# The long convolution of a mixing block runs longer beside the matrix products, and its norm moves behind a later chunk

### Which function is being tuned?

```python
proj = u @ w_in
xr, gr, conf_in, gate_a, gate_b = jnp.split(proj, IN_SPLITS, axis=-1)

xr = causal_depthwise_conv(xr, rnn_conv_w, rnn_conv_b)          # 4 taps
hr = rg_lru(xr, rglru_w_r, rglru_b_r, rglru_w_i, rglru_b_i, rglru_lambda)
ya = (hr * jax.nn.gelu(gr)) @ rnn_w_proj

glu = conf_in[..., :D_CONV] * jax.nn.sigmoid(conf_in[..., D_CONV:])
hb = causal_depthwise_conv(glu, conf_dw_w, conf_dw_b)           # 31 taps
hb = jax.nn.silu(layer_norm(hb, conf_ln_g, conf_ln_b))
yb = hb @ conf_w_proj

merged = jax.nn.sigmoid(gate_a) * ya + jax.nn.sigmoid(gate_b) * yb
out = merged @ mix_w_out
```

### Which lines change?

The chunk order becomes conf, xr, ga (first two), recurrent projection, ga (last two), gb1 (first half of gb), gr, ya, gb2 (second half), yb, mix. The convolution's products and taps are handed out in smaller portions up to the time of ya. Its mean stands before the last chunk of gr, its other statistics before the last chunk of ya. The first gate comes back from DRAM in pairs of tiles through a small buffer; the second half of the other gate stays on the chip. GpSimd's list is as before but for one count: 95 additions, the running sum for the norm, 25 additions, the sums of squares.

```diff
@@ gpsimd
             conv_sums(95, 120)
-            pool.wait_ge(s["sgb_store"], 128)
+            pool.wait_ge(s["sgb_store"], 96)
             pool.wait_ge(s["conv31p"], 120)
             ln_squares_sum(1, 1, 7)
@@ scalar
                 if i:
-                    conv_products(7)
+                    conv_products(6)
                 hi_step("conf", i, 2, 1)
                 conv_products(7)
...
-                conv_products(7)
+                conv_products(6)
...
-            for n in range(4):
-                gate("gb", sgb_dram, n)
-                conv_products(7 if n < 3 else 1)
+            gate("ga", sga_dram, 0)
+            conv_products(6)
+            gate("ga", sga_dram, 1)
+            conv_products(3)
...
-            gate("ga", sga_dram, 0)
+            gate("ga", sga_dram, 2)
             for f in range(KT):
                 act.wait_ge(s["bt_step"], 2 * f + 2)
                 A(TB[:, f], TB[:, f], ACT.Sqrt).then_inc(s["rnn_sqrt"], 1)
-            for n in range(1, 4):
-                gate("ga", sga_dram, n)
-                conv_products(7)
+            gate("ga", sga_dram, 3)
+            conv_products(3)
+            for n in range(2):
+                gate("gb1", sgb_dram, n)
+                conv_products(6)
             for n in range(4):
                 act.wait_ge(s["mm"], CB["gr"] + n + 1)
...
                 A(YH[:, 2 * n:2 * n + 2], XC[:, 2 * n:2 * n + 2], ACT.Copy).then_inc(s["yh_ready"], 2)
-                if n == 1:
-                    act.wait_ge(s["conv31p"], 120)
-                    ln_squares(1, HB, 0, 6)
-                if n == 2:
-                    ln_squares(1, HB, 6, 8)
+                if n < 3:
+                    conv_products(6)
             hi_step("gr", 1, 2, 1)
...
+            def gate_pair(n):
+
+                if n:
+                    act.wait_ge(free[(n - 1) % 2], UB["ya"] + (n - 1) // 2 + 1)
+                else:
+                    act.wait_ge(s["sgb_store"], 96)
+                act.dma_start(SGA[:], sga_dram[:, 2 * n:2 * n + 2]).then_inc(s["sg_load"], 16)
+
+            gate_pair(0)
+            conv_products(12)
...
             hi_step("ya", 0, 2, 0)
+            gate_pair(1)
+            act.wait_ge(s["conv31p"], 120)
+            ln_squares(1, HB, 0, 8)
+            hi_step("ya", 0, 2, 1)
+            gate_pair(2)
+            A(EPSC[:, 5:6], EPSC[:, 1:2], ACT.Ln)
+            hi_step("ya", 1, 2, 0)
+            gate_pair(3)
+            ln_mean_square(1)
+            ln_root(1)
+            for f in range(KT):
                 conf_silu(f)
                 if f:
                     conf_hi(f - 1)
...
@@ vector
-            for n in range(4):
-                lo_step("gb", n // 2, 2, n % 2)
-                conv_taps(8)
+            lo_step("ga", 0, 2, 0)
+            conv_taps(8)
+            lo_step("ga", 0, 2, 1)
+            conv_taps(4)
...
@@ tensor
-            gemm_chunk("ga", 0, 0, UH, UL)
-            gemm_chunk("ga", 0, 1, UH, UL)
+            gemm_chunk("ga", 1, 0, UH, UL)
+            gemm_chunk("ga", 1, 1, UH, UL)
+            gemm_chunk("gb1", 0, 0, UH, UL)
+            gemm_chunk("gb1", 0, 1, UH, UL)
+            gemm_chunk("gr", 0, 0, UH, UL)
+            gemm_chunk("gr", 0, 1, UH, UL)
+            gemm_chunk("gr", 1, 0, UH, UL)
             pe.wait_ge(s["r_ready"], KT)
             pe.wait_ge(s["i_ready"], KT)
             ln_shift(1)
-            gemm_chunk("ga", 1, 0, UH, UL)
-            gemm_chunk("ga", 1, 1, UH, UL)
-            gemm("gr", 2, UH, UL)
-            ln_stats(1, HB, 7)
+            gemm_chunk("gr", 1, 1, UH, UL)
             gemm_chunk("ya", 0, 0, YH, YL, ready=lambda k: (s["yl_ready"], k + 1))
             gemm_chunk("ya", 0, 1, YH, YL)
             gemm_chunk("ya", 1, 0, YH, YL)
+            ln_stats(1, HB, 7)
             gemm_chunk("ya", 1, 1, YH, YL)
+            gemm_chunk("gb2", 0, 0, UH, UL)
+            gemm_chunk("gb2", 0, 1, UH, UL)
             gemm_after("yb", 2, CHI, CLO, lambda k: (s["yl_ready"], 8 + k + 1))
```

More of the change, by code:

```diff
@@ L58 @@
 ROPE_STEPS = 11
-PHASES = [("ffn1", 22, 11), ("down1", 16, 4), ("wka", 2, 1), ("conf", 8, 4), ("xr", 4, 2), ("gb", 4, 2), ("ga", 4, 2), ("gr", 4, 2),
-          ("ya", 4, 2), ("yb", 4, 2), ("mix", 4, 2), ("wkb", 2, 1),
+PHASES = [("ffn1", 22, 11), ("down1", 16, 4), ("wka", 2, 1), ("conf", 8, 4), ("xr", 4, 2), ("ga", 4, 2), ("gb1", 2, 1), ("gr", 4, 2),
+          ("ya", 4, 2), ("gb2", 2, 1), ("yb", 4, 2), ("mix", 4, 2), ("wkb", 2, 1),
           ("ffn2", 22, 11), ("down2", 16, 4), ("wv", 4, 2), ("u", 4, 2), ("v", 4, 2), ("gs5", 4, 2),
@@ L140, in build_program @@
         G = at("gelu_gate", T0 + 12, [P, 2, L])
-        SGA = at("sig_gate_a", 64, [P, KT, L])
+        SGA = at("sig_gate_a", T0 + 12, [P, 2, L])
         SGB = at("sig_gate_b", H0 + 49, [P, KT, L])
         CHI = at("conf_hi", H0, [P, KT, L], F32R)
-        CLO = at("conf_lo", T0, [P, KT, L], F32R)
+        CLO = at("conf_lo", H0 + 65, [P, KT, L], F32R)
         UT = at("u_f32", T0, [P, 2, L])
@@ L387, in _ @@
             sp.dma_start(WRI[:, KT:2 * KT], I["rglru_w_i"].rearrange("h d e -> d h e")).then_inc(s["wri_load"], 16)
-            simple("gb", I["w_in"], 5 * D)
             simple("ga", I["w_in"], 4 * D)
+            simple("gb1", I["w_in"], 5 * D)
             simple("gr", I["w_in"], D)
             simple("ya", I["rnn_w_proj"])
+            simple("gb2", I["w_in"], 5 * D + 512)
             simple("yb", I["conf_w_proj"])
@@ L804, in _ @@
                 A(XR[:, 2 * n:2 * n + 2, 8:8 + L], PS[:, 2 * (n % 2):2 * (n % 2) + 2], ACT.Copy).then_inc(free[n % 2], 1)
-                conv_products(7)
+                conv_products(6)
             def gate(ph, dram, n):
                 hi_step(ph, n // 2, 2, n % 2)
-                m = (4 if ph == "ga" else 0) + n
+                m = (0 if ph == "ga" else 4) + n
                 j = n % 2
@@ L848, in _ @@
                     hi_step("gr", n // 2, 2, n % 2)
-                if n == 0:
-                    conv_products(4)
                 act.wait_ge(s["yf_ready"], n + 1)
                 A(YH[:, 2 * n:2 * n + 2], XC[:, 2 * n:2 * n + 2], ACT.Copy).then_inc(s["yh_ready"], 2)
-                if n == 1:
-                    act.wait_ge(s["conv31p"], 120)
-                    ln_squares(1, HB, 0, 6)
-                if n == 2:
-                    ln_squares(1, HB, 6, 8)
-            hi_step("gr", 1, 2, 1)
[L859 to L865, removed]
+                if n < 3:
+                    conv_products(6)
+            hi_step("gr", 1, 2, 1)
+            def gate_pair(n):
[6 more added lines that the diff above has]
+            conv_products(12)
             def conf_hi(f):
@@ L875, in _ @@
             hi_step("ya", 0, 2, 0)
-            for f in range(4):
+            gate_pair(1)
[9 more added lines that the diff above has]
+            for f in range(KT):
                 conf_silu(f)
@@ L879, in _ @@
                     conf_hi(f - 1)
[L880 to L887, removed]
             conf_hi(7)
             hi_step("ya", 1, 2, 1)
-            act.wait_ge(s["mm"], CB["yb"])
-            act.dma_start(SGB[:], sgb_dram).then_inc(s["sg_load"], 16)
+            act.wait_ge(free[1], UB["ya"] + 2)
+            act.wait_ge(s["sg_load"], 64)
+            act.wait_ge(s["mm"], CB["gb2"])
+            act.dma_start(SGB[:, 0:4], sgb_dram[:, 0:4]).then_inc(s["sg_load"], 16)
+            for j in range(2):
+                hi_step("gb2", 0, 2, j)
+                act.wait_ge(s["mm"], CB["gb2"] + j + 1)
+                A(SGB[:, 4 + 2 * j:6 + 2 * j], PS[:, 2 * j:2 * j + 2], ACT.Sigmoid).then_inc(free[j], 1)
             with act.Fori(0, 2) as i:
@@ L1560, in _ @@
                 conv_taps(1)
-            conv_taps(8)
+            conv_taps(5)
             for f in range(KT):
+                if f == 5:
+                    lo_step("ga", 1, 2, 0)
                 if f >= 2:
@@ L1578, in scan @@
                 V.tensor_tensor_scan(XC[:, f], RA[:, f], TB[:, f], 0.0, ALU.mult, ALU.add).then_inc(s["scan_done"], 1)
-            lo_step("ga", 0, 2, 0)
             for f in range(4):
                 scan(f)
[L1583 to L1588, removed]
-            lo_step("ga", 1, 2, 1)
-            conv_taps(8)
+            lo_step("ga", 1, 2, 1)
+            for f in range(4, KT):
+                scan(f)
+            for n in range(2):
+                lo_step("gb1", 0, 2, n)
+                conv_taps(4)
             for n in range(4):
@@ L1597, in _ @@
                     lo_step("gr", n // 2, 2, n % 2)
-                if n == 0:
-                    ln_shift(1, HB, 0, 6)
                 dve.wait_ge(s["yh_ready"], 2 * n + 2)
                 V.tensor_tensor(YL[:, 2 * n:2 * n + 2], xp, YH[:, 2 * n:2 * n + 2].bitcast(F32), ALU.subtract).then_inc(s["yl_ready"], 2)
[L1602 to L1605, removed]
+                if n < 3:
+                    conv_taps(5)
             lo_step("gr", 1, 2, 1)
+            conv_taps(8)
+            ln_shift(1, HB, 0, 6)
```

(26 more changed lines are left out.)

### Where does the old version spend its time?

The page is one execution under the profiler, slowest core; times in us unless marked ns, Lnnn a source line. Parts: engine busy times, 40 slices in busy tenths (PEclk is TensorE's granted clock), DMA queues, the critical chain, the costliest instruction groups (busy, mean ns, idle before and its releaser), DMA issues.

```text
span 1901.3 us, 22976 instructions
## 1 busy us (share of the span) xinstructions
PE 1826.0 (96%) x8904; PEld 1490.6 (78%) x8904; DVE 1065.3 (56%) x1092; ACT 817.8 (43%) x864; POOL 499.1 (26%) x644
## 2 busy tenths in 40 slices
PE   4999999999998999999999999989999999989998
PEld 3888888877886677787888888877998767877867
DVE  6565566567887996446323333369552536555452
ACT  3223223257666856227433432274232557323351
POOL 0411111033999391001000000050105994201100
PEclk8999999999999999999999999999999999999999
DMA  8566656553233233343322323355823322542411
GB/s 316 171 183 189 188 176 190 160 203 122 88 112 121 78 111 133 133 155 100 107 92 89 110 63 102 101 167 182 166 90 128 108 67 93 144 155 89 144 45 44
DMA packets 204213, 247.82 MB, mean 130 GB/s; under 512 B 5899, under 2 KB 184875, under 8 KB 202091
## 3 DMA queue, kind: packets, MB, share of 16 engines
q1 hardware_dynamic: 185643, 171.27, 28.3%
q0 software_dynamic: 13472, 51.42, 9.7%
q10 hardware_dynamic: 5024, 24.12, 3.4%
HBM read 227.39 MB, written 19.40 MB: 130 GB/s over the span
## 4 chain that ended last, share of the span: by engine, by line
PE 75%; POOL 9%; DVE 6%; ACT 4%; issue 3%; DMA 2%; SPq 1%; ACTq 0%; POOLq 0%; DVEq 0%
PE ps L2309 23%; PE ps L2112 20%; PE ps L2178 11%; POOL conv_out L488 8%; PE ps L2448 2%; PE ps L2489 2%; PE ps L2644 2%; PE ps L2142 2%; DVE w_lo L1223 2%; PE ps L2562 1%; ACT w_hi L605 1%; DMA w_raw<-in_ffn_w_gate 1%; PE ps L2477 1%; PE ps L2498 1%; PE ps L2544 1%
## 5 line engine op out<-in xcount | busy, mean ns | idle before, releaser
L1223 DVE TENSOR_TENSOR w_lo<-w_raw,w_hi 128x2048 fp32r<-128x2048 f32 x158 | 370.0, 2342 | 514.4 <-ACT w_hi L605 512.2
L605 ACT ACTIVATE w_hi<-w_raw 128x2048 fp32r<-128x2048 f32 x156 | 298.4, 1913 | 640.9 <-PE ps L2309 232.4
L2112 PE MATMUL ps<-u_hi,w_hi 128*128 128x512 f32 x656 | 260.3, 397 | 9.3 <-DVE w_lo L1223 9.3
L2112 PE MATMUL ps<-u_lo,w_hi 128*128 128x512 f32 x656 | 256.9, 392 | 0.0
L2112 PE MATMUL ps<-u_hi,w_lo 128*128 128x512 f32 x656 | 256.9, 392 | 0.0
L2309 PE MATMUL ps<-u_hi,w_hi 128*128 128x512 f32 x656 | 256.3, 391 | 0.0
L2309 PE MATMUL ps<-u_hi,w_lo 128*128 128x512 f32 x656 | 255.4, 389 | 0.0
L2309 PE MATMUL ps<-u_lo,w_hi 128*128 128x512 f32 x656 | 255.3, 389 | 0.0
L488 POOL TENSOR_TENSOR conv_out<-conv_out,conv_tap 128x512 f32<-128x512 f32 x120 | 195.2, 1627 | 77.9 <-ACT conv_tap L786 60.8
L2112 PEld LDWEIGHTS ps<-u_hi,w_hi 128*128 128x128 f32 x656 | 124.2, 189 | 38.3 <-DVE w_lo L1223 6.6
L2112 PEld LDWEIGHTS ps<-u_lo,w_hi 128*128 128x128 f32 x656 | 124.3, 190 | 26.3 <-issue 1.0
(11 more groups left out here) (507 smaller groups left out, 3285.3 us busy)
## 6 DMA issues: line engine op xcount, KB each, us to landing
w_raw<-in_w_in SPq DMA_DIRECT2D x44, 1024.0 KB, 5.2
ada_raw<-in_ada_w POOLq DMA_DIRECT2D x56, 512.0 KB, 4.7
w_raw<-in_ffn_w_gate SPq DMA_DIRECT2D x22, 1024.0 KB, 5.4
w_raw<-in_ffn_w_up SPq DMA_DIRECT2D x22, 1024.0 KB, 5.3
w_raw<-in_ffn_w_down SPq DMA_DIRECT2D x32, 704.0 KB, 4.6
ada_first<-in_ada_w SPq DMA_DIRECT2D x8, 1024.0 KB, 14.4
w_raw<-in_w_out SPq DMA_DIRECT2D x8, 1024.0 KB, 5.1
w_raw<-in_xa_wk SPq DMA_DIRECT2D x4, 1024.0 KB, 5.1
```

The costliest lines, as they stand in the source:

```text
L605: A(WHI[:, slot], WRAW[:, slot], ACT.Copy).then_inc(s["w_hi"], 1)
L1223: V.tensor_tensor(WLO[:, slot], WRAW[:, slot], WHI[:, slot].bitcast(F32), ALU.subtract).then_inc(s["w_lo"], 1)
L2112: ins = M(PS[:, 2 * j + t, 0:n], w[:, j, at_:at_ + P], a[:, k, 0:n], start=(k == 0 and q == 0), stop=(k == KT - 1 and q == 2))
```

### How long did it take before?

| what | before |
|---|---|
| median of 3 executions | 1905.66 us (1904.5 to 1906.13) |
| the profiled execution, its own time | 1903.11 us |
| its span | 1901.3 us |
| TensorE busy | 1826.0 us (96%) |
| VectorE, ScalarE, GpSimd busy | 1065.3, 817.8, 499.1 us |
| four chunks in a row (192 matmuls) in the chain of waits | 43.55 us |
| TensorE busy and mean granted clock, 600 to 640 us | 29.89 us, 0.91 |
| the same, 640 to 680 us | 39.92 us, 1.00 |
| the same, 680 to 720 us | 35.52 us, 0.91 |

### Faster or slower?

Run time went up by 0.83%.

The changed kernel takes 1923.74 us (median of 4, 1922.15 to 1924.24) beside 1905.89 us for the kernel before on the same chip: ratio 1.0083, 95% interval 1.007 to 1.0096. It is slower, by about 16 us by the ratio.

The account below looks back on a forecast made before the run. TensorE was taken as nearly always busy around the change, so only its remaining waits could be won. 1905.7 - 11 (waits won) + 5.5 (new late wait, net) = about 1900 us, range 1889 to 1911.

Parts of the forecast that it names:

- the recurrent projection would get shorter by about 6 us: Recurrent projection: with six tap products per chunk, three ahead of it, ScalarE should be punctual; about 6 us off.
- nearly all of a 4.5 us wait for a weight split would be won: TensorE's longest wait around the change, 4.5 us because ScalarE reaches its weight split late, should nearly all go.
- the 11 us that I had counted as won: Total gain claimed: about 6 us off the projection stage plus nearly all of the 4.5 us weight-split wait.
- the late convolution would cost a net 5.5 us: Before the fourth chunk of ya: work moved late opens a new wait of 3 to 12 us, partly absorbed; 5.5 net.
- the 108 to 117 us after the projection that I had allowed: Convolution's claimed end: 80 to 89 us of GpSimd work, starting about 28 us after the recurrent projection.
- Not 41: GpSimd additions claimed to follow the recurrent projection: some 41, at 1.76 to 1.98 us each.
- not 7.6: The norm's running sum on GpSimd, 1.27 + 6.30 us, claimed to fall among the late additions.
- the rate: GpSimd's claimed time per convolution addition: 1.76 to 1.98 us.
- one wait at the norm's statistics: After GpSimd's squares, before the statistics and the split of ya's fourth chunk: one new TensorE wait, 3 to 12 us.
- The way to the other side that I named: Gate chunks, gr and ya: slowed GpSimd and late splits make waits 16 us, giving 1911 us; slower by over 0.2%: 0.19.

### Why was the prediction wrong?

It said 1900 us, faster; the kernel takes 1923.7 us, 0.8% slower by the ratio (1.0083). The main cause is that two weight splits on ScalarE come late around the projection ya, for two reasons, and TensorE waits 6.2 and 7.2 us for them. The first stands behind tap products that go at GpSimd's pace, and GpSimd's additions end at 735.4 us, 31 us after ya has begun (704.4 us). The second stands behind the norm's eight steps, which the change has put ahead of it; it is late even when the additions are not. With twenty of the 120 additions left out and the second of these splits moved ahead of six of the norm's eight steps, the ratio fell from 1.0083 to 0.9976: 20.4 us, more than the whole loss.

- **That the recurrent projection would get shorter by about 6 us** was right. From its first matmul to the first of the chunk behind it, it took 26.2 us before (607.57 to 633.80) and 20.7 us after (584.41 to 605.14). ScalarE no longer runs behind GpSimd there, and its wait fell from 8.7 to 3.3 us.
- **That nearly all of a 4.5 us wait for a weight split would be won** was wrong in effect. That wait went, but one of 5.1 us came up ahead of the first chunk of gr. VectorE makes the low part for that chunk after eight scans. The last four run while GpSimd adds, and three of them, each with the product ahead of it, took some 2.0 us longer, as the changed kernel's timeline of VectorE shows, first without additions beside it, then with them, and in the last line in a gap between two runs of additions:

```profile
627.64 1.22 DVE L1591 TENSOR_TENSOR_SCAN xr_conv<-rnn_a,rnn_t 128x512 f32<-128x512 f32 x1
628.78 0.67 DVE L1589 TENSOR_TENSOR rnn_t<-rnn_t,xr_conv 128x512 f32<-128x512 f32 x1
...
637.56 1.77 DVE L1589 TENSOR_TENSOR rnn_t<-rnn_t,xr_conv 128x512 f32<-128x512 f32 x1
639.37 2.21 DVE L1591 TENSOR_TENSOR_SCAN xr_conv<-rnn_a,rnn_t 128x512 f32<-128x512 f32 x1
641.50 0.66 DVE L1589 TENSOR_TENSOR rnn_t<-rnn_t,xr_conv 128x512 f32<-128x512 f32 x1
```

  The Trainium skill, "SBUF — State Buffer", section "Who interferes with whom", says that a VectorE instruction with two SBUF inputs contends with a GpSimd instruction that reads SBUF; the trace agrees, 0.67 against 1.77 us for the same product of two SBUF tiles. With that low part put after the sixth scan and both late splits moved as well, the wait ahead of gr was gone. Of the 11 us that I had counted as won, some 4.6 us net were seen (ratio 0.9976), in the kernel where neither late split holds TensorE and twenty additions are left out.
- **That the late convolution would cost a net 5.5 us** is the step that failed. In its place stood two waits, of 6.2 and 7.2 us, worth 20.4 us together. That the cost would fall in ya and behind ScalarE was right; the size was not, for three reasons.
  First, the convolution ended later than the 108 to 117 us after the projection that I had allowed: 130 us. Not 41 but 44 additions followed it (81.8 us), the running sum took 10.5 us and not 7.6, and GpSimd stood still for 9.3 us more between them. I had the rate right (1.86 us per addition).
  Second, I put one wait at the norm's statistics. There were two, in two chains, and the second was not in my sum. With the first split moved ahead of eight of the tap products, its wait only went over to the statistics (6.6 us for the sums of squares) and the time stayed the same, ratio 1.0086: there the additions rule. With the split after the fourth chunk of ya moved ahead of six of the norm's eight steps, 11.6 us were gone at once: there ScalarE's order rules. That split needed nothing from the norm; the chunk that had held its weight slot had ended 12.7 us before it (762.2 against 774.9 us). With twenty additions left out, so that they ended 35 us earlier, that wait stayed whole, 7.4 us, while the first one went, none came up at the statistics, and 10.5 us were gained.
  Third, a wait costs more than its length. From the first matmul of ya to the first of yb the changed kernel took 88.87 us with TensorE busy for 74.53, and the kernel with twenty additions fewer and the second split moved took 69.49 us, busy for 69.05 (windows view: TensorE's busy time is the second number, the granted clock the third from the end):

```profile
704.41:793.28 88.87, 74.53 (x298) 58.65 (x296) 51.72 (x58) 45.67 (x55) 36.30 (x24) 0.92 0.34 116
704.16:773.65 69.49, 69.05 (x298) 55.41 (x297) 47.39 (x55) 36.13 (x41) 7.75 (x6) 1.00 0.38 128
```

  Of the 19.4 us between them 13.9 are idle time, nearly all of it the two waits, and 5.5 are the same matmuls taking longer: the mean granted clock was 0.92 with the waits, part of it at the lower level of 1.2 GHz, and 1.00 without. The Trainium skill, "TensorE: Matmul & The Clock Gate", section "What's actually happening", says that the throttled state is the default and that activity releases it; the trace agrees, with a mean clock of 0.73 in the stretch that holds the wait of 7.2 us, and 1.00 in the same stretch with that wait taken away.
- **The way to the other side that I named** (GpSimd slowed by VectorE, a blocked ScalarE, waits of 16 us in several chunks: 1911 us) had the direction right, and that a blocked ScalarE holds up a split in ya. The additions were no slower than I had allowed (1.86 us each), and the split behind the norm was not in it. Slower by over 0.2% had a chance of 0.19.

With three splits moved ahead (the two late ones and VectorE's low part for the first chunk of gr) and all work kept, the time comes back to the kernel before (ratio 1.0002) and the two largest waits left are for GpSimd, 7.6 us for the sums of squares and 3.6 us for the running sum. What the gates in pairs cost by themselves was not tried, and how much of the second wait is theirs stays open: each pair is loaded in ScalarE's program order, and ScalarE waits 3.86 us for a gate product ahead of the norm's mean square. With the split moved this holds up no matmul that the traces show.

### What carries over to other kernels?

When work is spread later on an engine that is off the critical path, sum that engine's whole list from its first idle moment to the new deadline, idle gaps and other work in the list too, and not only the number of operations moved. Then go through each in-order program that feeds the busy engine and ask what stands ahead of each feed: a weight split that has its slot free belongs ahead of work that waits for a slow neighbour. Count a wait of several us on TensorE at more than its length.

### What did the runs show of the hardware?

- Taking away a wait of 7.2 us on TensorE was worth 11.6 us, and taking away one of 6.2 us with the late additions behind it was worth 10.5 us. With both gone, the matmuls of that stretch were also busy for 69.05 us instead of 74.53, at a mean clock of 1.00 instead of 0.92.
- Scans and products of two SBUF tiles on VectorE took up to 2.6 times as long beside GpSimd's additions (0.67 to 1.77 us; 1.22 to 2.21 us for a scan), enough to make a weight split 5.1 us late, while the convolution taps that accumulate in PSUM kept near 0.8 us each.
